# Streaming expert weights one expert at a time: 2 MB units with 16 KB per partition, and both array halves on one expert

## The diff under test

A unit now holds the weights of one expert alone: 256 rows of gate and up (two rows of 8 KB for each partition) or 512 rows of down (four rows of 4 KB for each partition). What one partition receives of a unit is one piece of 16 KB; before it was two pieces of 8 KB, one of each expert. Units 0 to 3 and 4 to 7 are gate and up of the first and second expert, 8 and 9 and then 10 and 11 are down. Both column halves of the array hold the same tokens of one expert, and each takes its own half of the 512-column blocks. The biases are added by eight matmuls of 64 columns in place of four of 128. Each unit is given back when its own matmuls are done. The hidden work of the first expert follows unit 3, that of the second follows unit 7; combination and token work stand between other units than before. Since a partition holds neighbouring rows, the tokens are transposed with a stride of 2 and the hidden values with a stride of 4. The norm's gain is needed in that order too: a small load, two transposes and a copy are added at the start.

```diff
             def expert_unit(j, pair2, k):
-                dst = slot(LEAD + k).rearrange("p (e n) -> p e n", e=2)
                 if k < 8:
-                    src = a["w_gate_up"][0, bass.ds(pair2, 2), k * P:(k + 1) * P, :].rearrange("e p n -> p e n")
+                    e, r = k // 4, k % 4 * 2 * P
+                    src = a["w_gate_up"][0, bass.ds(pair2 + e, 1), r:r + 2 * P, :].rearrange(
+                        "o (p c) n -> p (o c n)", c=2)
                 else:
-                    r = (k - 8) * 2 * P
-                    src = a["w_down"][0, bass.ds(pair2, 2), r:r + 2 * P, :].rearrange(
-                        "e (p c) n -> p e (c n)", c=2)
-                sp.dma_start(dst, src).then_inc(full[(LEAD + k) % RING], 16)
+                    e, r = (k - 8) // 2, k % 2 * 4 * P
+                    src = a["w_down"][0, bass.ds(pair2 + e, 1), r:r + 4 * P, :].rearrange(
+                        "o (p c) n -> p (o c n)", c=4)
+                sp.dma_start(slot(LEAD + k), src).then_inc(full[(LEAD + k) % RING], 16)
...
+            sp.dma_start(gain_rows, a["norm_ffn"].rearrange("l (k n) -> (l k) n", n=2 * P)).then_inc(S["par_in"], 16)
...
+            for r in range(2):
+                t = tr(ps[:, 0, 256 + r:256 + DC:2], gain_rows[:, r:2 * P:2], cs(C_ID, 4, 4))
+            t.then_inc(S["par_mm"], 1)
...
+                for e in range(2):
+                    for g in range(2):
+                        for h in range(2):
+                            lo = g * D + h * 512
+                            mm(ps[h * 64:h * 64 + 64, G + 2 * e + g, :], oneh[0:96, e * 64:e * 64 + 64],
+                               biasb[0:96, lo:lo + 512], start=True, stop=False,
+                               tile_position=(0, h * 64), skip_group_check=True)
...
+                def gate_up(k):
+                    landed(k)
+                    e, kk = divmod(k, 4)
+                    w = slot(LEAD + k).rearrange("p (c n) -> p c n", c=2)
+                    for c in range(2):
+                        for g in range(2):
+                            for h in range(2):
+                                lo = g * D + h * 512
+                                t = mm(ps[h * 64:h * 64 + 64, G + 2 * e + g, :],
+                                       xT[:, 2 * kk + c, e * 64:e * 64 + 64], w[:, c, lo:lo + 512],
+                                       start=False, stop=(kk == 3 and c == 1),
+                                       tile_position=(0, h * 64), skip_group_check=True)
+                    t.then_inc(S["unit_done"], 1)
+
+                def turn_hidden(e):
+                    pe.wait_ge(S["hid_ready"], j * 2 + e + 1)
+                    for r in range(4):
+                        t = tr(ps[:, QQ + e, r * P:(r + 1) * P],
+                               ubuf[:, 512 * e + r:512 * e + r + 509:4], ident)
                     t.then_inc(S["hidt_mm"], 1)
...
                 def down(k):
+                    landed(k)
+                    e, half = divmod(k - 8, 2)
+                    w = slot(LEAD + k).rearrange("p (c n) -> p c n", c=4)
+                    for c in range(4):
                         for n in range(2):
+                            t = mm(ps[n * 64:n * 64 + 64, PP + e, :],
+                                   hidT[:, 4 * e + c, half * 64:half * 64 + 64], w[:, c, n * 512:(n + 1) * 512],
+                                   start=(half == 0 and c == 0), stop=(half == 1 and c == 3),
+                                   tile_position=(0, n * 64), skip_group_check=True)
                     t.then_inc(S["unit_done"], 1)
...
+                gate_up(0)
+                gate_up(1)
+                pe.wait_ge(S["y_ev"], j * 2 + 2)
+                gather(j + 1)
+                gate_up(2)
+                combine(j, 0)
+                gate_up(3)
+                turn_tokens(j + 1)
+                gate_up(4)
+                combine(j, 1)
+                gate_up(5)
                 combine_sample(j)
+                gate_up(6)
                 turn_hidden(0)
+                gate_up(7)
...
-                down(0)
-                down(1)
-                pe.wait_ge(S["hid_ready"], j * 2 + 2)
+                down(8)
+                down(9)
                 pe.wait_ge(S["gw_ev"], j + 2)
                 turn_hidden(1)
                 pe.wait_ge(S["hidt_ev"], j * 2 + 2)
-                down(2)
-                down(3)
+                down(10)
+                down(11)
```

More of the change, by code:

```diff
@@ L64 @@
 R_MIX, R_FFN, R_PLE, R_LB, R_CB, R_LG, R_LBI, R_HN, R_END = 0, 8, 16, 24, 32, 36, 40, 44, 48
+R_XG = R_END + CW * H
 def constants():
@@ L141, in program @@
         cst = sb("cst", C_END)
-        par = sb("par", R_END + CW * H)
+        par = sb("par", R_XG + DC)
         acc = sb("acc", NB * D)
@@ L203, in program @@
         par_rows = cacc[:, 0, 0:2 * P]
+        gain_rows = cacc[0:4, 1, 0:2 * P]
         crow = Kd[0:PAD, 0:W]
@@ L293, in program @@
             "gw_zero",
-            "unit_done", "oneh_ready", "sel_cur", "sel_ready", "selg_cur", "selg_ready", "half_done",
+            "unit_done", "oneh_ready", "sel_cur", "sel_ready", "selg_cur", "selg_ready",
             "gath_mm", "gath_ev",
@@ L414, in _ @@
             pe.wait_ge(S["cst_in"], 16)
-            pe.wait_ge(S["par_in"], 16 * 9)
+            pe.wait_ge(S["par_in"], 16 * 10)
             tr(ps[:, 0, 0:R_END], par_rows[0:R_END, 0:P], cs(C_ID, R_END, R_END))
             tr(ps[:, 0, 64:64 + CW * H], par_rows[0:CW * H, P:2 * P],
-               cs(C_ID, CW * H, CW * H)).then_inc(S["par_mm"], 1)
+               cs(C_ID, CW * H, CW * H))
+            for r in range(2):
+                t = tr(ps[:, 0, 256 + r:256 + DC:2], gain_rows[:, r:2 * P:2], cs(C_ID, 4, 4))
+            t.then_inc(S["par_mm"], 1)
             for b in range(NB):
@@ L705, in turn_tokens @@
                     for c in range(4 * n, 4 * n + 4):
-                        t = tr(ps[:, PP + n, (c % 4) * P:(c % 4 + 1) * P], gath[:, c * P:(c + 1) * P], ident)
+                        lo = 256 * (c // 2) + c % 2
+                        t = tr(ps[:, PP + n, (c % 4) * P:(c % 4 + 1) * P], gath[:, lo:lo + 255:2], ident)
                     t.then_inc(S["xt3_mm"], 1)
@@ L773, in turn_hidden @@
+                def turn_hidden(e):
[3 more added lines that the diff above has]
+                               ubuf[:, 512 * e + r:512 * e + r + 509:4], ident)
                     t.then_inc(S["hidt_mm"], 1)
                 def down(k):
-                    u = LEAD + 8 + k
-                    landed(8 + k)
-                    w = slot(u).rearrange("p (e c n) -> p e c n", e=2, c=2)
@@ L779, in down @@
-                    for c in range(2):
+                    landed(k)
+                    e, half = divmod(k - 8, 2)
+                    w = slot(LEAD + k).rearrange("p (c n) -> p c n", c=4)
+                    for c in range(4):
                         for n in range(2):
[L781 to L785, removed]
@@ L786, in down @@
-                    t.then_inc(S["unit_done"], 1)
[L788 to L803, removed]
+                            t = mm(ps[n * 64:n * 64 + 64, PP + e, :],
+                                   hidT[:, 4 * e + c, half * 64:half * 64 + 64], w[:, c, n * 512:(n + 1) * 512],
+                                   start=(half == 0 and c == 0), stop=(half == 1 and c == 3),
+                                   tile_position=(0, n * 64), skip_group_check=True)
@@ L804, in step @@
+                    t.then_inc(S["unit_done"], 1)
+                gate_up(0)
[9 more added lines that the diff above has]
+                gate_up(5)
                 combine_sample(j)
-                gate_up(7, (1, 3)).then_inc(S["unit_done"], 1)
-                pe.wait_ge(S["hid_ready"], j * 2 + 1)
+                gate_up(6)
@@ L1096, in step @@
                          ps[:, 6 + n, :].rearrange("p (c s) -> p c s", c=4)).then_inc(S["hidt_ev"], 1)
-                act.wait_ge(S["unit_done"], j * PER + PER)
-                for n in range(2):
-                    copy(ybuf[:, n * 512:(n + 1) * 512], ps[:, 4 + n, :]).then_inc(S["y_ev"], 1)
+                for e in range(2):
+                    act.wait_ge(S["unit_done"], j * PER + 10 + 2 * e)
+                    rows = slice(e * 64, e * 64 + 64)
+                    copy(ybuf[rows, 0:512], ps[0:64, 4 + e, :])
+                    copy(ybuf[rows, 512:D], ps[64:P, 4 + e, :]).then_inc(S["y_ev"], 1)
             with act.Fori(0, PAIRS) as j:
@@ L1226, in _ @@
             link(V.tensor_copy(par[:, R_END:R_END + CW * H], ps[:, 0, 64:64 + CW * H]))
+            link(V.tensor_copy(par[:, R_XG:R_XG + DC], ps[:, 0, 256:256 + DC]))
             link(V.tensor_tensor(lb_m, pcol(R_LB, H), pcol(R_LB + H, H), ALU.max))
@@ L1580, in weigh, with tokens_out @@
                 V.tensor_tensor(sel, sel, per_slot(curw), ALU.mult).then_inc(S["selg_ready"], 1)
-            def tokens_out(j, parts=range(2)):
-                for n in parts:
+            def tokens_out(j, e):
```

(29 more changed lines are left out.)

## The program it belongs to

```
h = rmsnorm(x, norm_ffn)
gates, chosen = softmax over the top 4 of 32 router logits of each token
for expert e, on the tokens that chose it:
    gu   = h @ w_gate_up[e] + b_gate_up[e]            # 1024 -> 2048
    gate = min(gu[:, :1024], 7);  up = clip(gu[:, 1024:], -7, 7)
    hid  = (up + 1) * gate * sigmoid(1.702 * gate)
    x   += gate_weight * (hid @ w_down[e] + b_down[e])  # 1024 -> 1024
```

## Baseline

| what | value |
|---|---|
| median time of three runs | 1234.39 us (1233.59 to 1236.21) |
| profiled execution: time, span | 1233.83 us, 1232.0 us |
| TensorE matmul busy | 1131.3 us (92%) |
| VectorE busy, ScalarE busy | 388.4 us (32%), 214.7 us (17%) |
| mean granted TensorE clock | 0.972 |
| DMA bytes, mean rate | 430.73 MB, 350 GB/s |
| DMA rate in the loop's slices | 420 to 423 GB/s |
| chain that ended last | DMA 50%, PE 40%, DVE 7% |

### One profiled run, no edit

The page is one execution under the profiler, slowest core; times in us unless marked ns, Lnnn a source line. Parts: engine busy times, 40 slices in busy tenths (PEclk is TensorE's granted clock), DMA queues, the critical chain, the costliest instruction groups (busy, mean ns, idle before and its releaser), DMA issues.

```text
span 1232.0 us, 14495 instructions
## 1 busy us (share of the span) xinstructions
PE 1131.3 (92%) x5788; PEld 468.6 (38%) x5805; DVE 388.4 (32%) x803; ACT 214.7 (17%) x338; POOL 39.5 (3%) x23
## 2 busy tenths in 40 slices
PE   5999999899999999899999998999999999999986
PEld 4775655433333333333333333333333333333333
DVE  5569966621303121212121212212121303030334
ACT  3531114411010111101010111011101010101024
POOL 3340000100000000000000000000000000000000
PEclk9999979799999999999999999999999999999998
DMA  9913121699999999999999999999999999999911
GB/s 284 362 36 137 69 77 64 236 401 421 422 422 422 423 422 422 422 422 422 422 422 422 422 422 422 422 422 421 423 422 421 421 423 422 422 422 422 420 45 39
DMA packets 68625, 430.73 MB, mean 350 GB/s; under 512 B 4881, under 2 KB 8925, under 8 KB 19351
## 3 DMA queue, kind: packets, MB, share of 16 engines
q1 hardware_dynamic: 63584, 425.42, 84.3%
q10 hardware_dynamic: 5015, 4.95, 1.3%
HBM read 428.53 MB, written 1.83 MB: 349 GB/s over the span
## 4 chain that ended last, share of the span: by engine, by line
DMA 50%; PE 40%; DVE 7%; ACT 1%; issue 1%; SPq 0%; ACTq 0%; DVEq 0%
DMA ring<-in_w_gate_up 49%; PE ps L758 18%; PE ps L463 5%; PE ps L473 5%; PE ps L782 5%; DVE arena L113 4%; PE ps L697 1%; PE ps L731 1%; PE ps L497 1%; PE ps L739 1%; DMA arena<-in_conv_w 1%; DVE arena L1358 1%; PE ps L771 0%; PE ps L651 0%; PE ps L751 0%
## 5 line engine op out<-in xcount | busy, mean ns | idle before, releaser
L758 PE MATMUL ps<-ring,arena 128*64 128x512 f32 x2048 | 478.2, 611 | 40.1 <-DMA ring<-in_w_gate_up 39.1
L758 PEld LDWEIGHTS ps<-ring,arena 128*64 128x64 f32 x2048 | 138.9, 139 | 339.8 <-issue 253.4
L782 PE MATMUL ps<-ring,arena 128*64 128x512 f32 x1024 | 228.1, 595 | 17.9 <-ACT arena L1095 10.8
L782 PEld LDWEIGHTS ps<-ring,arena 128*64 128x64 f32 x1024 | 77.1, 137 | 145.5 <-issue 124.5
L1586 DVE TENSOR_TENSOR arena<-ps,par 128x512 f32<-128x512 f32 x34 | 23.5, 692 | 234.3 <-PE ps L706 214.4
L1681 DVE TENSOR_TENSOR acc<-ps,acc 128x512 f32<-128x512 f32 x64 | 44.3, 692 | 140.6 <-PE ps L731 140.6
L1093 ACT ACTIVATE arena<-arena 128x512 f32<-128x512 f32 x32 | 20.1, 630 | 384.9 <-DVE arena L1647 384.9
L1568 DVE CAST arena<-cst 96x128 bf16 (+1 forms) x17 | 3.8, 222 | 261.5 <-PE ps L758 261.5
L473 PE MATMUL ps<-ring,arena 128*128 128x512 f32 x140 | 63.9, 611 | 1.1 <-DVE arena L1460 1.1
L463 PE MATMUL ps<-arena,ring 128*128 128x288 f32 x256 | 64.2, 409 | 0.4 <-DVE arena L1237 0.4
L731 PE MATMUL ps<-arena 128*128 128x512 f32 x128 | 63.5, 618 | 0.0
(11 more groups left out here) (263 smaller groups left out, 778.5 us busy)
## 6 DMA issues: line engine op xcount, KB each, us to landing
ring<-in_w_gate_up SPq DMA_DIRECT2D x128, 2048.0 KB, 23.3
ring<-in_w_down SPq DMA_DIRECT2D x64, 2048.0 KB, 25.4
ring<-in_w_in SPq DMA_DIRECT2D x5, 2048.0 KB, 19.8
ring<-in_w_out SPq DMA_DIRECT2D x2, 2048.0 KB, 15.4
ring<-in_w_in SPq DMA_DIRECT2D x2, 1024.0 KB, 12.6
arena<-in_w_ple_gate ACTq DMA_DIRECT2D x2, 768.0 KB, 5.5
arena<-in_w_ple_gate ACTq DMA_DIRECT2D x1, 1280.0 KB, 10.3
acc<-in_x_prompt SPq DMA_DIRECT2D x2, 512.0 KB, 4.7
```

Source lines behind the costliest of these rows:

```text
L758: t = mm(ps[e * 64:e * 64 + 64, G + n, :], xT[:, k, e * 64:e * 64 + 64], w[:, e, n * 512:(n + 1) * 512], start=False, stop=(k == 7), tile_ ...
L782: t = mm(ps[e * 64:e * 64 + 64, PP + n, :], hidT[:, 2 * k + c, e * 64:e * 64 + 64], w[:, e, c, n * 512:(n + 1) * 512], start=(k == 0 and c ...
```

## Measured

The edit saved 0.99% of the run time.

The changed kernel takes 1222.76 us (median of four runs, 1219.33 to 1223.74), the kernel before 1233.99 us in the same comparison: a ratio of 0.9901, 95% interval 0.9878 to 0.9924, or 9 to 15 us. The profiled execution took 1219.33 us with a span of 1217.5 us, so this one trace is that of the fastest of the four runs.

What follows compares the result with a forecast made beforehand. The prediction took the expert loop to be bound by its weight stream, with piece size the lever: 1234.4 - 13.9 (faster stream) + 0.5 (prologue) = 1221.0 us, range 1214 to 1232 us.

Steps and rivals of the forecast that it cites:

- The loop is bound by the stream, not by TensorE: Expert loop: a step's 25.17 MB at 422 GB/s takes 59.6 us, while TensorE works 53.5 us in a 58.45 us window.
- every unit's way from issue to TensorE: Expert loop: each unit reaches TensorE 23 to 26 us after issue, about five units of stream, queueing rather than awaiting slots.
- A packet costs 9.4 ns beside 0.0368 ns per byte: Weight stream: line through 2 KB and 8 KB pieces, giving 612 ns per 16 KB piece, 428.5 GB/s, 58.7 us per step.
- 915 us of saturated stream shrink by 13.9 us: Queue saturated from about 250 to 1,174 us: 915 us of it shrinks by 1.5%, 13.9 us.
- The small load, two transposes and a copy added at the start cost 0.5 us: Prologue: one small parameter load, two transposes and a copy add 0.5 us.
- The new order removes TensorE waits that cost nothing: Expert loop: giving units 6 and 7 back singly and earlier first-expert hidden work remove TensorE waits that cost nothing.
- The strongest way to the other side: Loop: 8 KB packets remain or memory limits at 422 GB/s, so nothing shrinks: 1235.5 us; no separate chance given.

## Review

### Why the prediction was right

**The cause is the size of the pieces in a loop bound by its weight stream.** Each partition's piece of a 2 MB unit went from 8 KB to 16 KB, and the stream from 421.9 to 428.5 GB/s, at a DMA share of 1.01 in both. With the pieces put back to 8 KB and everything else of the change kept, the kernel took 1235.43 us against 1234.87 before it (ratio 1.0008, 0.9989 to 1.0026); with 16 KB pieces and the old order of work, its units taken and given back in pairs, it took 1226.93 us (ratio 0.9927, 0.9901 to 0.9952). So at 8 KB the new order, the array halves on one expert and the giving back of each unit as soon as its own matmuls are done are together worth nothing, to within about 3 us. What they are worth at 16 KB was not isolated, because the pairs have costs of their own.

- *The loop is bound by the stream, not by TensorE.* Right. It was read from three things together: a DMA share of 1.01, a step of 25.17 MB that takes the time of its bytes at that rate, and TensorE busy for only 53.5 of 58.45 us. The trace after gives the margin more directly: in the first steps, on units loaded ahead, TensorE took 55.0 us per step by itself, against the stream's 58.7. (The prediction put every unit's way from issue to TensorE at 23 to 26 us; the chain of the trace before also has transfers of 21.8 us, and nothing hangs on it.) Making the stream slower with 4 KB pieces, at an unchanged number of expert matmuls, cost 26.0 us; the stream already ran at 409 GB/s there while an issue took SyncE only 0.37 us, so it was not the issuing.
- *A packet costs 9.4 ns beside 0.0368 ns per byte.* Right, and the step that carried the forecast. It was drawn from the 2 KB pieces of the input projection (387 GB/s) and the 8 KB pieces of the loop, and gave 428.5 GB/s for 16 KB and 409.6 for 4 KB; both were measured to the digit. A packet of 4, 8 and 16 KB took 160.0, 310.7 and 611.8 ns of an engine (bytes x 16 / rate). Without its fixed part the line gives an estimate of 16 / 0.0368 = 435 GB/s for ever longer pieces. The Trainium skill, "DMA: Bandwidth & Descriptors", section "Bandwidth", names a ceiling of 435.2 GB/s for the 16 ports into the on-chip memory. The line's limit agrees with it, but no run here reached it: the longest pieces ran at 428.5 GB/s.
- *915 us of saturated stream shrink by 13.9 us.* Right within what the runs resolve. (The slices that it was read from, 250 to 1,174 us, are 924 us; that would make it 14.0.) In the two traces, from the first gate and up matmul to the end of the last down matmul, the loop went from 938.5 us (238.64 to 1177.09) to 924.4 us (237.94 to 1162.32), 14.1 us less. The trace after is that of the fastest run; the medians differ by 11.2 us, with an interval of 9 to 15 us.
- *The small load, two transposes and a copy added at the start cost 0.5 us.* Not seen. The added load pushed the issue of the convolution weights from 5.75 to 6.06 us, yet the loop's first gate and up matmul started at 237.94 us, 0.7 us earlier than in the trace before. Nothing says that the addition helped: with the same addition and the pieces put back to 8 KB it started at 235.14 us, so starts differ by more than the term from trace to trace.
- *The new order removes TensorE waits that cost nothing.* Right in that they cost nothing, wrong in that it removes them. From 400 to 1150 us the waits of the gate and up matmuls for weights fell from 37.1 us to 19.4 us with the change, but those of the down matmuls rose from 1.8 to 12.4 us. With the pieces put back to 8 KB in the new order they were 21.7 and 25.2 us, together 46.9 us where the kernel before had 38.9, at the same time of the kernel. In a loop that the stream paces, less waiting at one place came back at another.
- *The strongest way to the other side* was that the hardware would still cut pieces to 8 KB, or that memory alone set the 422 GB/s. Neither held: 425.42 MB went out in 39,016 packets instead of 63,584, and the rate moved with the size of the pieces.

How much it matters that units are given back singly can be seen only against its opposite. Where 16 KB units were consumed and given back in pairs, the stream ran at the same 428 GB/s, but stood still 3.0 us longer at the loop's start, and 7.09 us of matmuls instead of 3.65 us followed the last landing. In the steady loop the rate was the same either way.

### What to carry to other kernels

When a loop's DMA share is at 1 and its step takes the time of its bytes, count the packets: two stretches of the same trace with different piece sizes give the cost of a packet and of a byte. Here those priced 4 KB and 16 KB pieces before either was run. Once pieces are long, little is left: from 8 to 16 KB was 1.6% of the rate, and by the same line all longer pieces together can bring at most another 1.5% (435 over 428.5, an estimate beyond the sizes that were run). A step would then take 57.9 us, still more than the 55.0 us of TensorE by itself. Read the chain of waits beside the DMA share, since it can name TensorE for most of its length in a loop that its transfers pace.

### What was not expected of the hardware

The chain's share of TensorE rose from 40% to 68% while the loop stayed bound by the same stream. With 4 KB pieces the chain named SyncE's queue of transfers for 62%, in a loop bound by that stream too.

The granted clock of TensorE rose with the order, and the time did not follow. Between 280 and 1150 us, windows of the kernel before read 0.97 to 1.00, and so did those of 16 KB pieces in the old order; in the new order they all read 1.00, with 4, 8 and 16 KB pieces. Two windows show the end of the loop, first of the kernel before and then of the changed one:

```profile
1150.00:1160.00 10.00, 8.03 (x42) 2.32 (x40) 3.10 (x5) 0.63 (x1) 0.00 (x0) 0.83 1.01 420
```

```profile
1150.00:1160.00 10.00, 8.19 (x38) 2.67 (x36) 0.00 (x0) 1.64 (x3) 0.00 (x0) 1.00 0.97 398
```

Before, TensorE idled 1.97 us for a unit just ahead of a fall, and from 1154 to 1156 us the granted clock was 0.50; the mean of 0.83 is a mixture of the levels of 2.4 and 1.2 GHz. In the changed kernel its waits for gate and up weights were at most 1.2 us between 400 and 1150 us. That the shorter waits are why the clock stayed up was not tested by itself. A mean gate and up matmul went from 611 ns, in the page before, to 598 ns:

```profile
L758 PE MATMUL ps<-ring,arena 128*64 128x512 f32 x2048 | 478.2, 611 | 40.1 <-DMA ring<-in_w_gate_up 39.1
```

With the pieces put back to 8 KB in the new order it was 598 ns as well, at the time of the kernel before: what the faster clock saved, TensorE then spent waiting for weights.

Executions of one kernel differ by several microseconds: thirteen of the kernel before lay between 1229.04 and 1237.74 us. Where that comes from was not looked into.
